# Splitting an expert's weight divisions 7 and 5 between its first and last unit, and clearing semaphores by ranges

## The edit

In an expert's first unit the own chunks 8 to 11 are divided, and 0 to 2 of the next; in its last unit 3 to 7 of the next. Ahead of the first expert's units, chunks 0 to 7 are divided in place of 0 to 9. Where first and last unit are one, three divisions instead of two (ScalarE) and instead of one (VectorE) stand ahead of the activation split. ScalarE makes one copy between the sigmoid and its request for the bias rows. The clears go out as one instruction for each run of neighbouring semaphore numbers.

```diff
@@ -99,8 +99,10 @@
             return sems[name]
 
         def clear_past(eng):
-            for s_ in past:
-                eng.sem_clear(s_)
+            numbers = sorted(s_.num for s_ in past)
+            for _, run in itertools.groupby(enumerate(numbers), lambda at: at[1] - at[0]):
+                run = [n for _, n in run]
+                eng.sem_clear(range(run[0], run[-1] + 1))
 
         @contextmanager
         def stage(keep, clear_own=False):
@@ -1402,13 +1404,13 @@
         def chunks_to_divide(e, p, first, last):
 
             if first:
-                yield e, p, 10
-                yield e, p, 11
+                for c in range(8, CHUNKS):
+                    yield e, p, c
                 if not final(e):
-                    for c in range(4):
+                    for c in range(3):
                         yield e + 1, 1 - p, c
             if last:
-                for c in range(4, 10):
+                for c in range(3, 8):
                     yield e + 1, 1 - p, c
 
         opening = lambda j: isinstance(j, int)
@@ -1733,7 +1735,7 @@
                 hi(0, 0, 4)
                 hi(0, 0, 5)
                 keep_x(0)
-                for c in range(6, 10):
+                for c in range(6, 8):
                     hi(0, 0, c)
                 nc.scalar.preload_act_table(ACT.Sigmoid)
                 act.wait_ge(sem("tiles_known"), 3)
@@ -1749,21 +1751,22 @@
                     following = expert_at(act, e + 1) if last else None
                     own = expert_at(act, e) if first and not opening(j) else None
                     if last:
-                        divide(2 if first else 1)
+                        divide(3 if first else 1)
                     if not opening(j):
                         act_hi(j - 1)
                     sigmoid(j)
+                    divide(1)
                     if last:
                         wait(act, sem("used4"), n)
                         bias_gu(following)
-                    divide(2)
+                    divide(2 if first and last else 1)
                     if opening(j):
                         act.wait_ge(sem("x_turned"), 3)
                         act.wait_ge(sem("used7"), 1)
                         nc.scalar.activation(xT, bank(B_X).bitcast(BF), ACT.Copy).then_inc(sem("xT_made"), 1)
                     else:
                         keep_x(j + 1)
-                    divide(2 if first else 1)
+                    divide(2)
                     if not opening(j):
                         result(j - 1)
                         if first:
@@ -1940,7 +1943,7 @@
 
                 lo(0, 0, 2)
                 dve.wait_ge(sem("last_entries_sent"), 1)
-                for c in range(3, 10):
+                for c in range(3, 8):
                     lo(0, 0, c)
                 dve.wait_ge(sem("tiles_known"), 3)
 
@@ -1953,7 +1956,7 @@
                             lo(*at)
 
                     if last:
-                        divide(1)
+                        divide(3 if first else 1)
                     if not opening(j):
                         act_lo(j - 1)
                     if last:
```

## The program it belongs to

```python
xs = tok[src]                                   # rows sorted by expert
gu = lax.ragged_dot(xs, w_gu, group_sizes) + b_gu[e_sorted]
g, u = gu[:, :EXPERT_FF], gu[:, EXPERT_FF:]
g = jnp.minimum(g, SWIGLU_LIMIT)
u = jnp.clip(u, -SWIGLU_LIMIT, SWIGLU_LIMIT)
act = (u + 1) * (g * jax.nn.sigmoid(SWIGLU_ALPHA * g))
out = lax.ragged_dot(act, w_down, group_sizes) + b_down[e_sorted]
```

## Where the time went without the edit

| what | value |
|---|---|
| time, median of 3 | 2610.47 us (2607.67 to 2612.74) |
| profiled execution: its time / its span | 2618.07 / 2616.4 us |
| TensorE, VectorE, ScalarE busy | 92%, 59%, 48% |
| TensorE idle ahead of expert products (L2128), whole run | 60.9 us; 28.7 of it ended by divisions on VectorE (L1870, 48 times), 27.4 by L1927 (9 times) |
| granted TensorE clock in 1930 to 1942, 1942 to 1946, 1946 to 1950 us | 1.00, 0.57, 1.00 |
| 2300 to 2400 us: TensorE, VectorE busy; DMA share | 99.97 us, 90.71 us; 1.03 |
| last instruction on VectorE | 2603.39 us, 1.28 long |

### Its profile

How to read it: one execution, slowest core, us unless ns; L and a number is a source line. 1 busy time by engine, 2 the same in 40 slices (tenths; PEclk the granted TensorE clock), 3 DMA queues, 4 the chain that set the end, 5 groups by cost and what they waited for, 6 DMA issues and landing times.

```text
span 2616.4 us, 55643 instructions
## 1 busy us (share of the span) xinstructions
PE 2401.2 (92%) x19131; PEld 1350.6 (52%) x19132; DVE 1546.7 (59%) x1837; ACT 1260.7 (48%) x1334; POOL 820.2 (31%) x946
## 2 busy tenths in 40 slices
PE   6999987799989959999998989899888999999991
PEld 2555554577755535555454545454444555555550
DVE  2222237566635675516437191957797777899975
ACT  1111144455632255415435171746677666777751
POOL 1122222500003353323333242334334343444322
PEclk9999989999999969999999999999999999999995
DMA  8000043430032286616647292969899888999974
GB/s 318 26 18 18 9 145 134 128 89 0 0 115 98 89 294 204 248 32 228 213 158 284 51 357 75 358 226 368 324 359 334 318 335 308 342 391 396 390 280 173
DMA packets 180296, 538.49 MB, mean 206 GB/s; under 512 B 20720, under 2 KB 37538, under 8 KB 180190
## 3 DMA queue, kind: packets, MB, share of 16 engines
q1 hardware_dynamic: 150668, 487.80, 49.3%
q0 software_dynamic: 26656, 46.85, 8.1%
q10 hardware_dynamic: 2916, 3.14, 0.4%
HBM read 493.12 MB, written 45.20 MB: 206 GB/s over the span
## 4 chain that ended last, share of the span: by engine, by line
PE 55%; DVE 7%; issue 4%; ACTq 1%; ACT 1%; DMA 1%; POOL 0%; DVEq 0%; POOLq 0%
PE psum L2128 44%; DVE arena L1870 5%; PE psum L2012 5%; PE psum L2117 2%; PE psum L2112 2%; PE psum L2106 1%; ACT arena L1673 1%; PE psum L2033 0%; DVE arena L1974 0%; ACTq L1342 0%; DVE arena L1975 0%; PE psum L2021 0%; DVE arena L1988 0%; DVE arena L1927 0%; DMA arena<-expert_inputs,arena 0%
## 5 line engine op out<-in xcount | busy, mean ns | idle before, releaser
L2128 PE MATMUL psum<-arena 128*64 128x512 bf16 x12528 | 1428.4, 384 | 60.9 <-DVE arena L1870 28.7
L2128 PEld LDWEIGHTS psum<-arena 128*64 128x64 bf16 x12528 | 720.6, 111 | 717.9 <-DVE arena L1870 51.8
L1870 DVE TENSOR_TENSOR arena<-arena 128x2048 bf16<-128x2048 f32 x384 | 863.6, 2286 | 181.3 <-ACT arena L1673 181.3
L1673 ACT ACTIVATE arena<-arena 128x2048 bf16<-128x2048 f32 x384 | 721.9, 1906 | 128.6 <-DVE arena L1870 75.2
L1582 POOL DMA_INDIRECT expert_sums<-arena x90 | 183.8, 2042 | 640.8 <-issue 618.2
L560 PE MATMUL psum<-arena 128*128 128x512 f32 (+2 forms) x864 | 298.9, 504 | 1.1 <-ACT arena L416 1.1
L560 PEld LDWEIGHTS psum<-arena 128*128 128x128 f32 x864 | 150.8, 190 | 133.8 <-issue 129.1
L1927 DVE TENSOR_TENSOR arena<-psum,arena 128x512 bf16<-128x512 f32 x87 | 59.7, 686 | 229.4 <-ACT arena L1720 229.4
L1716 ACT ACTIVATE arena<-psum 128x1024 bf16<-128x1024 bf16 x87 | 88.4, 1016 | 177.9 <-issue 177.9
L1552 POOL DMA_INDIRECT arena<-expert_inputs,arena x88 | 98.8, 1122 | 203.3 <-PE psum L2106 190.4
L1731 ACT ACTIVATE arena<-psum,arena 128x512 f32<-128x512 f32 x87 | 59.6, 685 | 204.5 <-PE psum L2128 204.1
(11 more groups left out here) (287 smaller groups left out, 2085.4 us busy)
## 6 DMA issues: line engine op xcount, KB each, us to landing
arena<-in_w_gu SPq DMA_DIRECT2D x256, 1024.0 KB, 15.0
arena<-in_w_down SPq DMA_DIRECT2D x128, 1024.0 KB, 12.5
arena<-in_w_ada SPq DMA_DIRECT2D x12, 2048.0 KB, 9.8
arena<-in_x_sample SPq DMA_DIRECT2D x16, 512.0 KB, 3.4
arena<-in_w_in SPq DMA_DIRECT2D x3, 2048.0 KB, 20.3
expert_sums<-arena SPq DMA_DIRECT2D x10, 512.0 KB, 6.4
expert_inputs<-arena SPq DMA_DIRECT2D x10, 512.0 KB, 2.8
x_after_mixing<-arena SPq DMA_DIRECT2D x9, 512.0 KB, 2.7
```

Source lines behind the costliest of these rows:

```text
L1673: nc.scalar.activation(high(e, p, c), raw[p][c], ACT.Copy).then_inc(sem(f"hi_made{c}"), 1)
L1870: nc.vector.tensor_tensor(w_lo[p][c], raw[p][c], high(e, p, c), ALU.subtract).then_inc(sem(f"lo_made{c}"), 1)
L2128: last = nc.tensor.matmul(bank(b)[group(g)], parts[part][:, cols], w[:, kk, g * H:(g + 1) * H], start=False, stop=(k == KT - 1 and part == 1))
```

## Timing with the edit

Change in run time: -1.3%.

The changed kernel takes 2580.89 us (2576.22 to 2584.71), the kernel before 2611.6 us beside it: ratio 0.9873, 95% interval 0.9854 to 0.9891. That is 31 us less; 45 us had been forecast. The profiled execution of the kernel before (2618.07 us) lies above its timed ones (2607.67 to 2612.92), that of the changed kernel (2580.91 us) at its median, so the spans of the two profiles, 2616.4 and 2579.2 us, differ by 37 us.

A forecast was written before the change was run, and what follows sets the result against it. The prediction took TensorE to set the expert stage's pace, held up by VectorE only after eight one-unit experts. It summed 2610.5 - 41 (waits and clock) - 10 (clears) + 6 (two-unit waits) = 2565 us, range 2548 to 2590.

The forecast's parts named there:

- The low part is ready in time behind a one-unit expert: Behind a one-unit expert the activations' low part comes 3.5 us earlier, before TensorE asks for it.
- The clock stays up, 20 us: Down products behind one-unit experts: the clock stays up; the eight slow groups exceed 5.18 us by 20 us together.
- The waits: -27.4 us, of which 7 us return in the chunk waits: Expert stage: TensorE's low-part wait goes, 27.4 us in all; 8 x 0.8 = 7 us returns waiting for chunks.
- the 0.8 us of the forecast: Gate and up chunks come about one division later, less what the earlier start gives: 0.8 us net, eight times.
- Two-unit experts lose 6 us, in eleven waits of 0.5 us: Seven divisions instead of six precede the low part in two-unit experts: a 0.5 us wait, some eleven times, 6 us.
- The clears, 10 us: Ranges take nearly all of 8.3 us at the end and about 2 us ahead of the expert stage: 10 us.
- the 2585 us that the forecast named for a clock that still falls: Side case for the whole kernel: if only the clock still falls, the time is 2585 us.

## Looking back

### Why the direction was right and the gain a third smaller than forecast

The kernel takes 2580.89 us instead of 2611.6, ratio 0.9873 (0.9854 to 0.9891). The forecast was 2565 us, range 2548 to 2590. The main cause of the gain is that TensorE no longer idles 3.3 us ahead of the down products behind each of eight one-unit experts (26.4 us) and that its clock stays at 1.00 there (18 us of busy time); new waits take 21 us of this back, and clears by ranges give 8.5 to 9.7 us. With the low part of the activations put back behind two divisions in first units and nothing else changed, the idle (3.74 us) came back behind all eight and the fallen clock behind seven. That kernel took 2664.03 us, which is more than the kernel before, because the edit also made fifteen idles of 1.92 us elsewhere.

- **The low part is ready in time behind a one-unit expert.** Right. VectorE finishes it 1 us before TensorE asks (1834.63 + 0.68 against 1836.30 us).
- **The clock stays up, 20 us.** Right. The chain before held eight groups of 48 down products of 6.96 to 8.31 us; after it holds none above 5.4 us from 1000 us on, and the expert products are busy 18 us less. The fallen clock at the opening of the expert stage, ahead of 1000 us, was there before and is there after. The 0.57 granted from 1942 to 1946 us before is a mixture of the two levels, 1.2 and 2.4 GHz: by single microseconds it was 0.69, 0.50, 0.50 and 0.61.
- **The waits: -27.4 us, of which 7 us return in the chunk waits.** This is the step that failed, and in its size. Of the 27.4 us, 1.0 is a wait at the end of the stage that was never behind a one-unit expert and stays. Eight times the 0.8 us of the forecast would be 6.4 us, not 7. What weighs more: the forecast counted VectorE's divisions and had no term for ScalarE. Before, ScalarE ended an expert's last unit with two copies behind the result, and its queue made the reads of unit and expert numbers and the branches for the next expert partly while they ran, so that 1.73 us stood bare:

```profile
1905.25 3.70 ACT L1673 ACTIVATE arena<-arena 128x2048 bf16<-128x2048 f32 x2
1910.68 3.71 ACT L1673 ACTIVATE arena<-arena 128x2048 bf16<-128x2048 f32 x2 [1.73 <-issue]
```

After the change nothing runs behind the result, and the reads stand bare for 3.27 us. The one-unit expert begins that much later, the low part inside it is awaited for 0.9 us (eight times, 7 us in all), and the chunk waits are 38.4 us against 28.7, 9.7 us more instead of 7. With two of the four reads moved to where they are used the gap was 1.88 us, the 0.9 us wait went, the chunk waits were 35.9 us, 7 us above the kernel before as the forecast had it, and a round of four units took 75.4 us instead of 76.8. That kernel as a whole took 2579.07 us, which can't be told from 2580.89, since the moved reads cost 8.6 us in waits at other experts.
- **Two-unit experts lose 6 us, in eleven waits of 0.5 us.** Right in kind and number: eleven new waits of 0.32 to 0.38 us, 3.9 us together (one at 1045.97 us, ten from 2060 us on).
- **The clears, 10 us.** Right within what the times can tell. With clears by ranges as the only change the kernel before took 2604.21 instead of 2613.67 us, ratio 0.9968 (0.995 to 0.9985), about 8 us. In the traces the stretch at the end is 7.8 us shorter and the one ahead of the expert stage 1.9 us; of the latter 0.7 us was left where the first matmuls behind it ran longer at the low clock (16.28 instead of 14.64 us, and 16.27 us in the changed kernel).
- **ScalarE's copy ahead of its request for the bias rows** had no term in the sum. With it undone the changed kernel took 2582.98 us, ratio to the kernel before 0.9892 (0.9863 to 0.992), and TensorE's waits ahead of the expert products stayed as they were (50.7 us instead of 50.5).

By the measured terms: low part waits 15.3 us less, chunk waits 9.7 more, clock 18 to 20 less, clears 8.5 to 9.7 less, which is 32 to 35 us; the medians give 31 and the spans of the profiled executions 37. The forecast of the same terms was 45. The measured time lies near the 2585 us that the forecast named for a clock that still falls, but the clock did not fall: the time alone would have pointed to the wrong cause.

One more difference was neither forecast nor tested. TensorE's wait for its first gathered rows was 12.8 us in the kernel before and 12.2 with only the clears changed, but 6.8, 8.7, 8.9 and 9.4 us in the four kernels with the new order, which divides eight chunks instead of ten ahead of the first expert. It may be a further gain of 3 to 6 us; there is one profile of each kernel, and no run separates it.

This is the queue of ScalarE in the profile. The sequencer's reads, here 0.28 to 0.45 us for the load alone, cost nothing while a copy of 1.9 us runs and stand bare where none does.

```profile
1799.75 0.05 ACT arena L1733
...
1800.41 0.45 ACTq L1341
...
1801.20 0.29 ACTq L1347
...
1802.16 0.45 ACTq L1344
...
1802.94 0.28 ACTq L1344
...
1803.70 1.92 ACT arena L1675
```

These are pieces of the chain of the changed kernel between the last result and the first copy of the one-unit expert (start us, us, ACTq is ScalarE's sequencer); between them stand the register operations and branches of the same lines. In the kernel before the same four loads begin at 1907.36, 1908.15, 1909.12 and 1909.91 us, the first two under a copy that ends at 1908.95. The Trainium skill, page "TensorE: Matmul & The Clock Gate", section "Architectural detail: the array is 16× 32×32, not 1× 128×128", gives ScalarE a queue of 8 entries in strict order; the traces agree that operations already handed over go on while the sequencer reads, and none of them shows the number 8.

### What to carry to other kernels

Where work is moved out of the tail of a loop body, ask what the sequencer did beneath it: reads of registers and branches for the next body were partly free there and stand bare afterwards, 1.5 us more at each one-unit expert in this kernel. When an engine is behind by a fixed amount of work, order it so that the operand of which the wait is longest comes first, and let the rest come in pieces that the reader takes one by one; six waits of 0.3 to 1.6 us left the clock up, where one of 3.3 us did not. Clearing semaphores one by one at the end of a program is on the path: 143 clears took 8.3 us, six by ranges 0.5.

### What the runs showed of the hardware that was not expected

With the low part put back behind two divisions, the granted clock fell at seven of eight equal idles of 3.74 us (the 48 products behind them took 6.72 to 8.33 us) and stayed at 1.00 at the eighth (5.37 us), with the same work ahead of it in the program. In the kernel before it fell at all eight idles of 3.3 us. What makes the one case differ these runs do not show. The fall is not tied to the restart: in the kernel before it came while TensorE was still idle at five of the eight (0.83 from 1399 to 1400 us, with no matmul in it), and the 48 products then took 8.12 to 8.31 us, and at the end of the idle or just behind it at the other three, where they took 6.96 to 7.06 us. Waits for chunks ahead of the idle are not needed: in the changed kernel, at the opening of the expert stage, one idle of 3.19 us behind 5.6 us of unbroken work at full clock brought the clock from 1.00 to 0.50, and 48 products took 7.32 us.

A clear of a range takes longer than a single one, up to 132 ns against 25 ns as recorded. But single ones come only every 58 ns (8.3 us for 143), so few long ones are far cheaper: six start within 0.5 us.
